# First sixteen experts over five slots by a table, x times alpha by ScalarE, and other seams

**Profile.** How to read it: one execution, slowest core, us unless ns; L and a number is a source line. 1 busy time by engine, 2 the same in 40 slices (tenths; PEclk the granted TensorE clock), 3 DMA queues, 4 the chain that set the end, 5 groups by cost and what they waited for, 6 DMA issues and landing times.

```text
span 1309.7 us, 17174 instructions
## 1 busy us (share of the span) xinstructions
PE 1223.9 (93%) x6506; PEld 559.4 (43%) x6506; DVE 383.9 (29%) x856; ACT 288.9 (22%) x723; POOL 29.7 (2%) x39
## 2 busy tenths in 40 slices
PE   7999999999999999898889999999999999988985
PEld 3576663433343333333244557433443333333332
DVE  2565552221222212121232446321222212221114
ACT  0354321221122111121101233221122112111111
POOL 1100000000000000000000000000000000000000
PEclk9999999999999999999989999999999999999998
DMA  8830568999999999999976308689999999999995
GB/s 334 277 129 10 214 248 353 415 418 417 417 417 416 417 418 418 417 418 412 365 300 223 129 10 320 260 349 419 416 416 416 418 418 418 418 416 417 418 411 198
DMA packets 86222, 449.31 MB, mean 343 GB/s; under 512 B 7280, under 2 KB 7408, under 8 KB 54928
## 3 DMA queue, kind: packets, MB, share of 16 engines
q1 hardware_dynamic: 77280, 414.04, 77.9%
q0 software_dynamic: 8880, 34.38, 7.6%
HBM read 447.34 MB, written 1.05 MB: 342 GB/s over the span
## 4 chain that ended last, share of the span: by engine, by line
PE 63%; DMA 30%; DVE 2%; SPq 2%; issue 2%; ACT 1%; DVEq 0%; POOLq 0%
DMA ring<-in_l_exp_up_dram 27%; PE bank L1063 25%; PE bank L616 9%; PE bank L1074 8%; PE bank L938 4%; PE bank L1020 3%; PE bank L1096 3%; PE bank L958 2%; SPq L369 2%; DMA mring<-in_l_w_qkv_dram 1%; PE bank L641 1%; PE bank L1172 1%; PE bank L667 1%; PE bank L628 1%; PE bank L1043 1%
## 5 line engine op out<-in xcount | busy, mean ns | idle before, releaser
L1063 PE MATMUL bank<-ring,xg 128*64 128x512 f32 x2016 | 452.5, 594 | 39.2 <-DMA ring<-in_l_exp_up_dram 39.2
L1063 PEld LDWEIGHTS bank<-ring,xg 128*64 128x64 f32 x2016 | 151.1, 137 | 333.9 <-issue 299.9
L1074 PE MATMUL bank<-ring,pt_sb 128*64 128x512 f32 x1008 | 233.8, 598 | 7.4 <-ACT pt_sb L1399 7.3
L1853 DVE SCALAR_TENSOR_TENSOR mix<-bank,gate_of,mix 128x256 f32<-128x256 f32 x64 | 30.9, 484 | 442.6 <-ACT mix L1392 442.6
L616 PE MATMUL bank<-mring,xT 128*128 128x512 f32 (+1 forms) x320 | 134.9, 579 | 5.1 <-DMA mring<-in_l_w_qkv_dram 2.4
L1867 DVE TENSOR_TENSOR yl<-bank,yh 128x512 fp32r<-128x512 f32 x128 | 88.5, 691 | 159.3 <-ACT yh L1405 159.3
L1392 ACT ACTIVATE mix<-bank 128x256 f32<-128x256 f32 x64 | 24.6, 384 | 462.7 <-PE bank L1063 462.7
L1074 PEld LDWEIGHTS bank<-ring,pt_sb 128*64 128x64 f32 x1008 | 68.6, 136 | 129.7 <-issue 120.2
L1405 ACT ACTIVATE yh<-bank 128x512 fp32r<-128x512 f32 x128 | 76.4, 597 | 184.9 <-PE bank L1074 184.9
L616 PEld LDWEIGHTS bank<-mring,xT 128*128 128x128 f32 x320 | 60.3, 195 | 71.3 <-issue 67.1
L1861 DVE COPY xg<-bank 128x512 f32<-128x512 f32 x64 | 43.8, 690 | 125.0 <-PE bank L1020 125.0
(11 more groups left out here) (228 smaller groups left out, 859.0 us busy)
## 6 DMA issues: line engine op xcount, KB each, us to landing
ring<-in_l_exp_down_dram SPq DMA_DIRECT2D x126, 1024.0 KB, 18.4
ring<-in_l_exp_gate_dram SPq DMA_DIRECT2D x118, 1024.0 KB, 15.2
ring<-in_l_exp_up_dram SPq DMA_DIRECT2D x118, 1024.0 KB, 17.3
mring<-in_l_w_qkv_dram POOLq DMA_DIRECT2D x5, 2048.0 KB, 8.8
mring<-in_l_w_out_dram POOLq DMA_DIRECT2D x4, 2048.0 KB, 8.4
ring<-in_l_exp_gate_dram SPq DMA_DIRECT2D x16, 512.0 KB, 14.3
ring<-in_l_exp_up_dram SPq DMA_DIRECT2D x16, 512.0 KB, 15.5
mring<-in_l_w_in_dram POOLq DMA_DIRECT2D x3, 2048.0 KB, 15.5
```

The source lines that it names most:

```text
L1063: ins = mm(bank[1][b * CAP:(b + 1) * CAP, :], xg[buf][k][:, c:c + CAP], wgu(s)[:, :, k, :], start=(k == 0), stop=(k == KD - 1))
L1074: ins = mm(s_bank[n][b * CAP:(b + 1) * CAP, :], comb[:, buf, j * P + b * CAP:j * P + (b + 1) * CAP], wd(s)[:, j, n * 512:(n + 1) * 512], s ...
L1853: stt(h_sb, bank[1][:, FF:2 * FF], gate_of[:, j:j + 1], sil, ALU.mult, ALU.mult).then_inc(S["h_ready"], 1)
```

**Timings so far.**

- median of 3 runs: 1311.55 us (1311.24 to 1313.3)
- the profiled execution: 1311.53 us, span 1309.7 us
- TensorE busy: 1223.9 us (93%)
- VectorE busy, ScalarE busy: 383.9 us (29%), 288.9 us (22%)
- GpSimd busy: 29.7 us (2%)
- moved by DMA: 449.31 MB, mean 343 GB/s
- chain that ended last: TensorE 63%, DMA 30%

**Reference program.**

```python
# x: [1, 256, 1024] float32
for layer in (0, 1):
    m = sparse_latent_mixer(x, ...) if layer == 0 else moba_mixer(x, w_qkv, w_out)
    x = layer_norm(alpha * x + m, ln1_g, ln1_b)             # alpha = 4 ** 0.25
    scores = sigmoid(x @ w_router)                          # 64 experts
    # 4 of 8 groups, then 8 experts, by scores + bias; w = 2.5 * scores / their sum
    routed = sum(w[e] * (silu(x @ w_gate[e]) * (x @ w_up[e])) @ w_down[e]
                 for e in chosen)                           # gate, up: 1024x256; down: 256x1024
    shared = (silu(x @ ws_gate) * (x @ ws_up)) @ ws_down
    x = layer_norm(alpha * x + routed + shared, ln2_g, ln2_b)
```

**Change tried.**

- The first sixteen experts get their slots from a table (HOME) that goes through all five, and FREED says which experts each finished pair makes room for. The side slot takes experts 3, 8 and 14. The refill of the first pair's gate and up parts (experts 5 and 6) goes in two halves, the first after the first half of that pair's products.
- ScalarE writes x times alpha into the four sum banks; TensorE only opens them with four short bf16 matmuls, and its four fp32 matmuls go. The opening of the experts is inside TensorE's loop now.
- The low part of x for the second tile moves from GpSimd to VectorE, the shared expert's product behind the selection on VectorE, and the rank matmuls ahead of the last shared products.
- At the start x comes in two tiles and the first w_in chunk in halves. At the layers' seam a second w_qkv chunk is loaded ahead, twelve matmuls of no result follow the experts, and the first product is taken in halves. The norm's statistics of tile 0 are taken as its banks end, and the output is stored in halves.

```diff
+HOME = [1, 2, 3, SIDE, 0, 1, 2, 3, SIDE, 0, 1, 2, 3, 0, SIDE, 2]
+TURN = [HOME[:e].count(HOME[e]) + 1 for e in range(OPENING)]
+LOADS = [HOME.count(s) + ((E_N - OPENING) // RING if s < RING else 0) for s in range(RING + 1)]
+FREED = [(5, 6), (7, 8), (9, 10), (11, 12), (13, 14), (15, 17), (16, 19), (18,)]
...
+CHUNKS = [16] * 4 + [32, 96, 16, 16, 32] + [0, 16, 0] + [16] * 5 + [32]
+CHUNK_VALUE = [sum(CHUNKS[i] for i in range(n % MR, n + 1, MR)) for n in range(len(CHUNKS))]
+QKV_CHUNK = (9, 11, 10, 12, 14, 13)
...
-        xg_at = [[home["xT"] + 2 * D * i for i in range(4)] + [slot1 + 4 * D + 2 * D * i for i in range(4)],
-                 [home["x"] + 2 * D * i for i in range(4)] + [slot2, slot2 + 2 * D, home["xg6"], home["kfull"] + 3 * D]]
+        xg_at = [[home["xT"] + 2 * D * i for i in range(4)] + [slot2, slot2 + 2 * D, home["xg6"], home["kfull"] + 3 * D],
+                 [home["x"] + 2 * D * i for i in range(4)] + [slot1 + 4 * D + 2 * D * i for i in range(4)]]
...
-            sp.dma_start(x[:, :, :], A["x"][0].rearrange("(t p) d -> p t d", p=P)).then_inc(x_in, 16)
+            for t in range(NT):
+                sp.dma_start(x[:, t, :], A["x"][0, t * P:(t + 1) * P, :]).then_inc(x_in[t], 16)
...
+                    sp.wait_ge(chunk_in[10 % MR], CHUNK_VALUE[10])
...
-                def fifth_to_eighth(w):
-
-                    gate_up_done(w, 1)
-                    expert_gate_up(1, 5)
-                    expert_gate_up(2, 6)
-                    down_done(w, 1)
-                    expert_down(1, 5)
-                    expert_down(2, 6)
-                    gate_up_done(w, 2)
-                    expert_gate_up(3, 7)
-                    down_done(w, 2)
-                    expert_down(3, 7)
-                    pair_gate_up(w, 1, 2)
-
-                fifth_to_eighth(0)
+                def home(e):
+
+                    return HOME[e] if e < OPENING else e % RING
+
+                def opening(w):
+
+                    for half in range(2):
+                        if half == 0:
+                            sp.wait_ge(S["gu_half"], w + 1)
+                        else:
+                            gate_up_done(w, 1)
+                        ks = slice(4 * half, 4 * half + 4)
+                        for e in FREED[0]:
+                            for m, src in enumerate((weights("gate", e), weights("up", e))):
+                                sp.dma_start(wgu(home(e))[:, m, ks], src.rearrange("(p k) f -> p k f", k=KD)[:, ks]).then_inc(
+                                    S["early_in"] if half else S[f"gu_in{home(e)}"], 16)
+                    for n, freed in enumerate(FREED):
+                        if n:
+                            gate_up_done(w, n + 1)
+                            for e in freed:
+                                expert_gate_up(home(e), e)
+                        down_done(w, n + 1)
+                        for e in freed:
+                            expert_down(home(e), e)
+                    pair_gate_up(w, 4, 2)
+
+                opening(0)
...
-                    sp.dma_start(mring[:, 0, :].rearrange("p (k n) -> p k n", k=KD),
-                                 A[p_names[1] + "w_qkv"][:, 0:512].rearrange("(p k) n -> p k n", k=KD)).then_inc(first_qkv_in, 16)
+                    for at, landed in ((0, first_q_in), (D, first_k_in)):
+                        sp.dma_start(mring[:, 2 * at // D, :].rearrange("p (k n) -> p k n", k=KD),
+                                     A[p_names[1] + "w_qkv"][:, at:at + 512].rearrange("(p k) n -> p k n", k=KD)).then_inc(landed, 16)
...
-                sp.wait_ge(x_ready, 3 * NT + t + 1)
-                sp.dma_start(out[0, t * P:(t + 1) * P, :], x[:, t, :]).then_inc(out_done, 16)
-            sp.wait_ge(out_done, 16 * NT)
+                for n in range(2):
+                    c = slice(n * 512, (n + 1) * 512)
+                    sp.wait_ge(out_ready, 2 * t + n + 1)
+                    sp.dma_start(out[0, t * P:(t + 1) * P, c], x[:, t, c]).then_inc(out_done, 16)
+            sp.wait_ge(out_done, 16 * 2 * NT)
...
-                    for a, w in IN_CHUNKS:
+                    s = next_chunk()
+                    for half, landed in enumerate((first_half_in, chunk_in[s])):
+                        ks = slice(4 * half, 4 * half + 4)
+                        pool.dma_start(mring[:, s, :].rearrange("p (k n) -> p k n", k=KD)[:, ks],
+                                       A[pre + "w_in"][:, 0:512].rearrange("(p k) n -> p k n", k=KD)[:, ks]).then_inc(landed, 16)
+                    for a, w in IN_CHUNKS[1:]:
...
-                    for n in range(1, 6):
-                        columns(A[pre + "w_qkv"], (n % 3) * D + (n // 3) * 512, 512)
+                    for n in (2, 1, 3, 5, 4):
+                        if n == 1:
+                            next_chunk()
+                        else:
+                            columns(A[pre + "w_qkv"], (n % 3) * D + (n // 3) * 512, 512)
...
-                pool.wait_ge(x_ready, (2 * l + 1) * NT)
-                pool.wait_ge(part_ready, NT * (l + 1))
-                pool.tensor_tensor(xl[1][:, :, :], x[:, 1, :].rearrange("p (i k) -> p k i", k=KD), xh[1][:, :, :].bitcast(F32),
-                                   ALU.subtract).then_inc(rest_ready, 1)
...
+            def product_of_halves(l, chunk):
+
+                m = mring[:, chunk % MR, :].rearrange("p (k n) -> p k n", k=KD)
+                w = open_work((l, "proj", 0, 0))
+                for kh in range(2):
+                    if l == 0 and kh == 0:
+                        pe.wait_ge(first_half_in, 16)
+                    else:
+                        chunk_landed(pe, chunk)
+                    copied((l, "xT", 0, kh))
+                    for k in range(4 * kh, 4 * kh + 4):
+                        ins = mm(w[:, :], xT[:, k, 0:P], m[:, k, :], start=(k == 0), stop=(k == KD - 1))
+                close_work(ins, (l, "proj", 0, 0))
+
+            def keep_clock(n):
+
+                for _ in range(n):
+                    mm(bank[0][:, :], identb[:, :], maskb[:, :], start=True, stop=True)
...
+            for i in range(8):
+                pe.transpose(bank[0][:, i % 4 * P:(i % 4 + 1) * P], ident, ident)
...
-                    for t in range(NT):
-                        turned("xT", t)
-                        product(0, "proj", 0, xT, 0, 512, [t])
+                    product_of_halves(0, 0)
+                    turned("xT", 1)
+                    product(0, "proj", 0, xT, 0, 512, [1])
...
+                    keep_clock(12)
                     transposed(1, "xT", 0)
-                    turned("xT", 0)
-                    product(1, "proj", 0, xT, 9, 512, [0])
+                    product_of_halves(1, QKV_CHUNK[0])
                     transposed(1, "xT", 1)
-                    product(1, "proj", 1, xT, 10, 512, [0])
+                    product(1, "proj", 1, xT, QKV_CHUNK[1], 512, [0])
                     turned("xT", 1)
-                    product(1, "proj", 0, xT, 9, 512, [1])
-                    product(1, "proj", 1, xT, 10, 512, [1])
+                    product(1, "proj", 0, xT, QKV_CHUNK[0], 512, [1])
+                    product(1, "proj", 1, xT, QKV_CHUNK[1], 512, [1])
...
+                def open_sums():
+
+                    for kh in range(2):
+                        copied((l, "yT", 1, kh))
+                    for t in range(NT):
+                        for n in range(2):
+                            ins = mm(bank[4 + 2 * t + n][:, :], identb[:, :], maskb[:, :], start=True, stop=True,
+                                     skip_group_check=True)
+                    ins.then_inc(sums_open, 1)
...
-                def residual(t):
-
-                    for n in range(2):
-                        mm(bank[4 + 2 * t + n][:, :], con("alpha"), x[:, t, n * 512:(n + 1) * 512],
-                           start=True, stop=False, skip_group_check=True)
...
-                shared(1, 1).then_inc(sh_gu, 1)
+                open_sums()
+                shared(1, 1, [0])
                 ranks()
-                residual(0)
+                shared(1, 1, [1]).then_inc(sh_gu, 1)
...
+                        if piecewise and k == KD // 2 - 1:
+                            ins.then_inc(S["gu_half"], 1)
...
-                    return ins
+                            ins.then_inc(S["window_done"], 1)
...
-                    gate_up(oct, ((1, w * RELOADS + 1), (2, w * RELOADS + 1)), 0, 0, piecewise=True)
-
-                def pair(w, o, buf, j, first=False, last=False):
+                    gate_up(oct, opening_slots(w, 0), 0, 0, piecewise=True)
+
+                def opening_slots(w, p):
+
+                    return [(HOME[e], w * LOADS[HOME[e]] + (TURN[e] + (HOME[e] == 0))) for e in (2 * p, 2 * p + 1)]
...
+                        late = (f"late_in{half}", w * 64 + 64) if last and j >= 2 else None
+                        if first and j >= 2:
+                            late = ("early_in", w * 64 + 64)
```

(156 more changed lines are left out.)

8 lines of the change are left out of this document (4 added, 4 removed).

**Forecast.** The prediction took the expert stages to be bound by the weight stream, with DMA engines full at 417 GB/s. Its sum was 1311.5 - 16.6 (experts) - 2.5 (start) - 6 (seam) - 1.6 (end) = 1284.8 us; predicted 1285, range 1277 to 1294 us.

**Effect.** Faster: a run takes 0.92% less time than it did.

The kernel after takes 1298.95 us, the median of four runs (1297.23 to 1300.64), against 1311.39 us before: ratio 0.9908, 95% interval 0.9895 to 0.992. It is 12.4 us faster, where 26 us were forecast. The profiled execution took 1300.64 us, its span is 1298.5 us.

What follows compares the result with a forecast made beforehand.

Steps and rivals of the forecast that it cites:

- 8.3 us in a layer, 16.6 us in all: Expert stages of both layers: the weight stream becomes continuous earlier, saving 8.3 us a layer, 16.6 us in all.
- an earlier first refill (3.5 us): Experts' start: the half refill restarts the stream when four of eight steps are done, about 3.5 us earlier.
- a slot for expert 8 (4.1 us): Expert stage, 210 to 217 us: the side slot for expert 8 fills the gap, about 4.1 us with its neighbour.
- the routing (0.7 us): Before the experts: the reordered routing lets the weight stream start some 0.7 us earlier.
- TensorE's idle time in a later stretch: Long window, 375 to 600 us: TensorE's idle 19.3 us exceeds 8.3, so it doesn't become the bound.
- add nothing of their own: Expert stage: the four alpha matmuls that leave TensorE shorten a part not last in line, so gain nothing.
- The start, 2.5 us: Kernel start: with half of the first w_in chunk, the first product can begin about 2.5 us earlier.
- The seam, 6 us: Between the layers: first product's lower clock, the 2.41 us w_qkv wait and earlier statistics, together 6 us saved.
- The end, 1.6 us: Kernel end: statistics and half stores give another 1.6 us.
- the feared way to a slower kernel: Before TensorE's first gather and in a table delaying refills: some 20 us stalls a layer, 1316 us; slower: chance 0.02.

**Why the prediction missed, and what made the kernel faster.**

**Forecast and outcome.** 1285 us (1277 to 1294) was forecast and 1298.95 us measured. Faster was right; the size was twice too large.

**What made it faster.** Nearly all of the 12.4 us comes from the parts of the change that do not touch the experts' slots and their refill. With the old slots and the whole refill put back, and all else new, the kernel took 1299.78 us against 1311.23 us of the kernel before beside it, 11.4 us faster. The largest of these parts is the seam between the layers: from the last gate and up product to the second w_qkv chunk's first product it went from 28.67 to 22.62 us in that kernel's profile, 6.05 us less. Of these, 2.41 us are the wait for the w_qkv chunk, which is loaded ahead now; 2.23 us are the first product, which ran at 2.4 GHz and took 7.10 us instead of 9.33 us; and 1.41 us come before it, as it starts 14.63 instead of 16.04 us after the last gate and up product. The norm's sums, for one, are formed 1.79 us after the last scatter matmuls begin instead of 2.77 us (in the profiles of the kernels after and before). The start and routing gave 2.35 us and the end 1.3 us. The rest came in the expert stages, 1.3 and 2.0 us; I put it down to the alpha matmuls, below. These are sizes read from stages of single profiles. But for the twelve matmuls of no result, none of these parts was undone alone.

**The step that failed: "8.3 us in a layer, 16.6 us in all" for the weight stream.** The forecast added up an earlier first refill (3.5 us), a slot for expert 8 (4.1 us) and the routing (0.7 us), and took it that this lead lasts to the end of the stage. The two parts for the slots, the table and the refill in halves, turned out to be worth 0.8 us in all in the change as it stands (1299.78 us with both put back, 1298.95 us with them), and the two expert stages became only 1.86 and 2.91 us shorter. The gaps that the forecast meant to fill were filled. Counted as time in which the loads moved less than their later 417 GB/s, the stream had lost 13.7 us over the first 44 us of layer 0's experts before and 6.4 us after, 7.3 us better, near the 8.3 us forecast. But the lead was given back. At 288 us, in layer 0, SyncE had filled every free slot, and TensorE did the shared expert's down product (7.06 us) and then a pair's gate and up products before any pair of slots came free, at 302.3 us. That cost the stream 4.1 us in layer 0 and 4.0 us in layer 1. With the shared expert's product moved 16 pairs later the hole was gone and the kernel took 1291.11 us, 7.8 us less. The forecast used TensorE's idle time in a later stretch to show that TensorE would not be the bound, and never asked whether a stream that runs further ahead meets full slots again on the way. Before the change it did not: in the same stretch, 299.88 to 313.88 us, it moved 417 GB/s, as it was too far behind to fill the slots.

**The two parts are limited together.** With the table of slots alone (the whole refill back) the kernel took 1298.29 us, with the half refill alone (the old slots back) 1300.62 us, with neither 1299.78 us. All three lie within 2 us of the 1298.95 us with both, inside the spread of the runs. With the shared expert's product moved, the kernel with neither took 1301.37 us and the kernel with both 1291.11 us. So the two are worth 0.8 us as the change has them and 10.3 us once the lead can be kept. That is also why the move is worth nothing without them.

**A smaller part of the miss: the size of the 8.3 us.** Even where the lead is kept, the two parts are worth 10.3 us, 5.2 us a layer, and not 7.6 us (the 8.3 us without the 0.7 us booked on routing). With neither the stream lost 11.8 us in layer 0, not the 13.7 us of before, so 1.9 us of what they were to bring came without them. The forecast took the whole loss of before as theirs to remove.

**That the four alpha matmuls "add nothing of their own": wrong by the trace.** Two of these matmuls, which put x times alpha into the sum banks, took 1.92 us. They stood between the first pair's gate and up products and its down products. The start of the first pair's gate and up products to the second's was 14.42 us before (181.88 to 196.30) and 12.98 us after (179.23 to 192.21). All slots are full in that stretch, so the end of each pair is when the stream gets work, and TensorE sets its pace there. With the old slots and the whole refill, the new kernel first waits for an expert's weights 213.0 us (layer 0) and 213.4 us (layer 1) after its first gate and up product, where that pair's products begin; before it was 214.3 and 215.0 us. So most of what that kernel gained in the expert stages it had gained by then. This and the 1.9 us between 13.7 and 11.8 us fit the alpha matmuls; it was not tried alone. The chain of layer 0 before and after:

```profile
181.88 7.02 PE bank L1063 x32
188.90 1.92 PE bank L974 x4
...
196.30 6.87 PE bank L1063 x32
```

```profile
179.23 7.04 PE bank L1124 x32
...
192.21 6.87 PE bank L1124 x32
```

**The start, 2.5 us: near.** The first product begins at 9.01 instead of 11.80 us, 2.8 us earlier. A new wait of 1.83 us follows, on VectorE's first rotary step, which waits for the constants' table to land at 22.4 us; where the two chunks' products end and the transposes begin, at 38.65 instead of 40.80 us, 2.15 us were left.

**The routing, 0.7 us a layer: small, as forecast, but the way there was another.** Under GpSimd's subtraction of 2.88 us a VectorE operation on 128x128 took 2.82 us; it takes 0.29 us now that the subtraction is VectorE's own (2.00 us). The selection is ready 3.3 us earlier in layer 0, but the gathers start 2.9 us earlier and the first gate and up product 2.65 us, of which 2.15 us are the start's.

**The seam, 6 us: right in some executions.** The 6 us were made up of the w_qkv wait, the clock of the first product and the earlier statistics. It was 6.05 us in the profile with the old slots and whole refill, where the first product took 7.10 us. In the profile of the kernel after it was 2.94 us: the clock fell to 1.2 GHz at 652 us, 3 us after the twelve matmuls of no result, and that product took 10.13 us. The first product in the chain with the old slots and whole refill, and in that of the kernel after:

```profile
653.74 7.10 PE bank L665 x16
```

```profile
652.96 10.13 PE bank L668 x16
```

Without those matmuls the kernel took 1299.55 us, no different within the spread. Both levels occur in the kernel's own times, 1297.2 and 1297.6 us at a mean clock of 0.997 and 1300.3 and 1300.6 us at 0.994. The page "TensorE: Matmul & The Clock Gate" of the Trainium skill, part 1, says that "the default state is throttled, and activity releases the throttle"; these traces agree, as each low stretch at the seam begins in the norm, in which TensorE has little or nothing to do, and ends while the products run (in the kernel after from 652.3 to 659 us). Why the clock stayed up in four of six profiles with the same norm and the same twelve matmuls, they do not show.

**The end, 1.6 us: 1.2 us measured.** The loop entry and the count of windows before the first gather, the feared way to a slower kernel, cost no more than a wait of 0.74 us.

**What to carry to other kernels.**

When loads are made to run ahead, follow the lead to the next place where every buffer is full: it is kept only if the consumer frees one there in time. A long piece of work that frees no buffer (here 7.06 us of the shared expert) belongs into a stretch where the consumer waits for loads anyway, not into one where the loads wait for it. Two changes that fill the same buffers do not add up, and both look worthless while a third thing takes the lead back; undo them together as well as singly.

**What the runs showed of the hardware.**

- A VectorE operation with two inputs in SBUF took as long as the GpSimd operation beside it. Before the change, in the timeline:

```profile
167.34 2.88 POOL L552 TENSOR_TENSOR xl<-x,xh 128x1024 fp32r<-128x1024 f32 x1 [68.76 <-ACT xh L1359]
167.56 2.82 DVE L1802 TENSOR_TENSOR kfull<-kfull,cst 128x128 f32<-128x128 f32 x1
170.41 0.29 DVE L1804 TENSOR_TENSOR kfull<-kfull 128x128 f32<-128x128 f32 x1
```

  The first VectorE operation ends 0.16 us after GpSimd's, the next of the same size takes 0.29 us, and so does the first one itself in the kernel after, where GpSimd does nothing beside it. The page "SBUF — State Buffer" of the Trainium skill, section "SBUF: two separate sides", describes an exclusive lock for such pairs, in which the later one blocks for the whole instruction; the trace agrees.
- Loads of 512 KB (half of a matrix, 4 KB a partition) moved less than those of 1 MB while the DMA engines were as busy. In the 14 us that hold the split refill the share was 1.01 in the two kernels with the whole refill, but only 345 and 358 GB/s were moved, against 421 GB/s at 1.02 before, where the loads were whole. That is 2 to 2.5 us of stream time, and none of it was in the forecast. No run loads the same matrices whole in the new kernel, so that the size of the loads is the reason is argued.
- TensorE's granted clock also fell away from the seam. With the old slots alone put back, one pair's gate and up products at 543.83 us of layer 0 took 8.80 us instead of 7.10 us, with the clock at 1.2 GHz from about 545 to 548.5 us, after a wait for weights of 1.96 us. In the run without the matmuls of no result it did so in layer 1's attention, after a stretch of short matmuls and a wait of 1.62 us for w_out, a wait that is new with the change (0.9 us in its own profile):

```profile
757.00:759.00 2.00, 1.43 (x10) 0.92 (x8) 0.92 (x3) 1.10 (x5) 0.00 (x0) 1.00 0.98 389
759.00:761.00 2.00, 1.54 (x12) 0.80 (x10) 0.53 (x1) 0.60 (x1) 0.00 (x0) 1.00 1.02 387
761.00:763.00 2.00, 0.84 (x1) 0.39 (x2) 1.48 (x4) 1.80 (x8) 0.00 (x0) 0.83 0.09 33
763.00:765.00 2.00, 2.00 (x4) 0.91 (x3) 1.00 (x3) 0.13 (x2) 0.00 (x0) 0.50 0.00 0
```

- The four times of one kernel spread by 1.8 to 3.6 us, so parts worth 1 us can't be told from four runs.
